# Local attention's scores, turns and outputs reordered onto separate banks, and the latent heads' rotated scores taken over all 128 rows

**Trace summary.** The page is one execution under the profiler, slowest core; times in us unless marked ns, Lnnn a source line. Parts: engine busy times, 40 slices in busy tenths (PEclk is TensorE's granted clock), DMA queues, the critical chain, the costliest instruction groups (busy, mean ns, idle before and its releaser), DMA issues.

```text
span 2064.0 us, 27110 instructions
## 1 busy us (share of the span) xinstructions
PE 1973.5 (96%) x9952; PEld 1442.4 (70%) x9952; DVE 1426.0 (69%) x3051; ACT 474.1 (23%) x998; POOL 918.1 (44%) x661
## 2 busy tenths in 40 slices
PE   7999999999979999999989999999999999999995
PEld 6888876878747985688876666666666666666563
DVE  3673024333362656647999999899989989987767
ACT  4122223133562325732222010100101010010100
POOL 4354432427443653423534555454555544453332
PEclk9999999999989999999999999999999999999998
DMA  9565422515301321114448999999999999999997
GB/s 248 163 219 197 144 91 92 187 58 173 91 2 44 103 66 52 42 62 156 131 175 363 417 422 422 422 421 420 417 420 416 417 417 418 409 420 421 411 422 241
DMA packets 92625, 527.05 MB, mean 255 GB/s; under 512 B 10048, under 2 KB 14576, under 8 KB 42992
## 3 DMA queue, kind: packets, MB, share of 16 engines
q1 hardware_dynamic: 49680, 246.95, 32.3%
q0 software_dynamic: 37440, 270.55, 32.1%
q10 hardware_dynamic: 5408, 8.34, 2.0%
HBM read 518.46 MB, written 7.34 MB: 255 GB/s over the span
## 4 chain that ended last, share of the span: by engine, by line
PE 39%; DMA 28%; DVE 21%; POOL 5%; issue 4%; ACT 2%; SPq 0%; DVEq 0%; POOLq 0%; ACTq 0%
PE ps L837 28%; DMA work<-in_peer_uv,consts 14%; DMA ring<-in_peer_uv,consts 13%; DVE tables L2072 3%; POOL work L2642 2%; POOL ring L2642 2%; DVE work L2047 2%; DVE ring L2047 2%; PE ps L924 2%; PE ps L866 2%; PE ps L788 1%; PE ps L913 1%; DVE hT L2072 1%; PE ps L1114 1%; ACT work L2270 1%
## 5 line engine op out<-in xcount | busy, mean ns | idle before, releaser
L1247 PE MATMUL ps<-work,tmp 128*128 128x512 f32 x1008 | 450.0, 600 | 24.1 <-DVE tmp L2097 24.0
L1222 PE MATMUL ps<-hT,work 128*128 128x256 f32 x2048 | 465.9, 382 | 0.0
L1222 PEld LDWEIGHTS ps<-hT,work 128*128 128x128 f32 x2048 | 385.2, 190 | 75.8 <-issue 29.6
L2553 POOL TENSOR_TENSOR w_lo<-ring,w_hi 128x1024 fp32r<-128x1024 f32 (+2 forms) x116 | 275.2, 2380 | 349.1 <-ACT w_hi L2165 349.0
L1247 PEld LDWEIGHTS ps<-work,tmp 128*128 128x128 f32 x1008 | 190.9, 192 | 250.0 <-issue 215.3
L2642 POOL DMA_INDIRECT work<-in_peer_uv,consts x128 | 233.0, 1820 | 265.0 <-DVE tables L2072 216.6
L2642 POOL DMA_INDIRECT ring<-in_peer_uv,consts x128 | 235.3, 1838 | 253.2 <-DVE tables L2072 227.2
L2165 ACT ACTIVATE w_hi<-ring 128x1024 fp32r<-128x1024 f32 (+2 forms) x116 | 120.5, 1041 | 374.7 <-PE ps L837 263.9
L2047 DVE CUSTOM_DVE_ANT_0 ring<-ring,tables 128x1024 f32<-128x1024 f32 x128 | 155.4, 1222 | 46.7 <-DMA ring<-in_peer_uv,consts 44.7
L2047 DVE CUSTOM_DVE_ANT_0 work<-work,tables 128x1024 f32<-128x1024 f32 x128 | 155.2, 1222 | 43.6 <-DMA work<-in_peer_uv,consts 43.1
L837 PE MATMUL ps<-w_hi,x_hi 128*128 128x512 f32 (+2 forms) x480 | 183.7, 383 | 1.1 <-DVE tmp L1595 1.1
(11 more groups left out here) (353 smaller groups left out, 3080.2 us busy)
## 6 DMA issues: line engine op xcount, KB each, us to landing
work<-in_u_steps SPq DMA_DIRECT2D x64, 1024.0 KB
work<-in_peer_v SPq DMA_DIRECT2D x64, 1024.0 KB
ring<-in_a_w_in SPq DMA_DIRECT2D x48, 512.0 KB, 4.4
ring<-in_ada_w SPq DMA_DIRECT2D x48, 512.0 KB, 5.0
ring<-in_peer_w_q SPq DMA_DIRECT2D x32, 512.0 KB, 3.5
ring<-in_a_w_out SPq DMA_DIRECT2D x16, 512.0 KB, 4.1
ring<-in_b_w_in SPq DMA_DIRECT2D x16, 512.0 KB, 4.2
ring<-in_c_in SPq DMA_DIRECT2D x12, 512.0 KB, 3.8
```

The source lines that it names most:

```text
L1222: mm = pe.matmul(ps[:, 4 + s, j * DT:(j + 1) * DT], u_ring[:, s, j, k, :], hT[:, k, GATHERED * P:T], start=(k == 0), stop=(k == KD - 1))
L1247: mm = pe.matmul(ps[:, 2 * t + half, :], tmp[:, s, j * DT + t * P:j * DT + (t + 1) * P], v_ring[:, s, j, half * BANK:(half + 1) * BANK], s ...
L2553: pool.tensor_tensor(w_lo[q % NPIECE][:, 0:n], ring[:, at:at + n], w_hi[q % NPIECE][:, 0:n], ALU.subtract).then_inc(w_split, 1)
```

**Timings so far.**

- median of 3 executions: 2065.94 us (2065.33 to 2066.59)
- the profiled execution's own time: 2065.84 us
- its span: 2064.0 us
- TensorE busy: 1973.5 us, 96%
- VectorE, GpSimd, ScalarE busy: 1426.0, 918.1, 474.1 us
- chain that ended last: PE 39%, DMA 28%, DVE 21%, POOL 5%, issue 4%, ACT 2%

**Task.**

```python
# local attention
scores = jnp.einsum('bnqkgd,bnjkd->bnkgqj', q, k_band).astype(jnp.float32)
scores = scores * (SWA_HEAD_DIM ** -0.5) + bias[None, None]
...
p = jnp.exp(scores - m)
p = p / (jnp.sum(p, axis=-1, keepdims=True) + jnp.exp(sink - m))
o = jnp.einsum('bnkgqj,bnjkd->bnqkgd', p.astype(v_band.dtype), v_band)
o = o.reshape(b, s, SWA_Q_WIDTH) * jax.nn.silu(gate)
return x + o @ w_out
...
# latent attention: q_pe and k_pe are 64 wide
k_m = jnp.concatenate([k_nope, jnp.broadcast_to(k_pe, (B, MLA_HEADS, S, MLA_ROPE))], axis=-1)
q_m = jnp.concatenate([q_nope, q_pe], axis=-1)
out_m = causal_attention((q_m,), (k_m,), (1.0,), v_m, MLA_QK ** -0.5)
```

**Change tried.** The local unit's score jobs run in the order 2, 3, 0, 1; the turned probabilities have all four `near` banks, and the outputs move to `far[0]` and `far[1]`. VectorE and TensorE take a unit's scores first and its turned copies after them. The low parts of query blocks 0 and 1 come together, ahead of the last unit's reciprocal sums, and ScalarE makes their high parts one after the other. The second half of `b_out` runs its last two of four weight pieces tile by tile. The rotated key is kept in two copies, each with the other 64 rows zeroed by a 0/1 scale column, and the rotated score is taken over 128 rows; ScalarE makes the copies once the rotations are done.

```diff
@@ -30,6 +30,7 @@
 SWA_JOBS = SWA_H // SWA_KV // 2
 SWA_PT, SWA_OUT = 3, 5
 SWA_BUFFERS = 3
+SWA_ORDER = (2, 3, 0, 1)
 MLA_H, NOPE, ROPE = 4, 128, 64
 Q_LAT, KV_LAT = 384, 256
 DIFF_H = 4
@@ -185,25 +186,20 @@
     for t in range(NT):
         jobs.put(near[t], "b_in", 3, t)
     for v in range(2, SWA_UNITS + SWA_PT - 1):
-        for i in range(SWA_JOBS):
-            if v < SWA_UNITS:
-                jobs.put(far[i], "swa_s", v, i)
-            if i % 2 and v >= SWA_PT:
-                for c in range(2):
-                    jobs.put(near[c], "swa_pT", v - SWA_PT, i - 1 + c)
-        if v >= SWA_OUT and v % 2:
-            for half in range(2):
-                jobs.put(near[2 + half], "swa_o", (v - SWA_OUT) // 2, half)
+        for i in SWA_ORDER if v < SWA_UNITS else ():
+            jobs.put(far[i], "swa_s", v, i)
+        for i in range(SWA_JOBS) if v >= SWA_PT else ():
+            jobs.put(near[i], "swa_pT", v - SWA_PT, i)
+        for half in range(2) if v >= SWA_OUT and v % 2 else ():
+            jobs.put(far[half], "swa_o", (v - SWA_OUT) // 2, half)
     for t in range(NT):
-        if t == 1:
-            for i in range(SWA_JOBS):
-                jobs.put(near[i], "swa_pT", SWA_UNITS - 1, i)
-        if t == 2:
-            for half in range(2):
-                jobs.put(near[2 + half], "swa_o", NT - 1, half)
-        jobs.put(far[t], "b_out", 0, t)
+        for i in range(SWA_JOBS) if t == 1 else ():
+            jobs.put(near[i], "swa_pT", SWA_UNITS - 1, i)
+        for half in range(2) if t == 2 else ():
+            jobs.put(near[half], "swa_o", NT - 1, half)
+        jobs.put(far[(t + 2) % NT], "b_out", 0, t)
     for t in range(NT):
-        jobs.put(near[t], "b_out", 1, t)
+        jobs.put(near[(t + 2) % NT], "b_out", 1, t)
     jobs.skip(NT)
     for k in range(KD):
         jobs.add("xT_c", k)
@@ -396,6 +392,7 @@
         modcol = sb("modcol", [P, 6, KD])
         csil = sb("csil", [P, KD])
         lam = sb("lam", [P, 8])
+        own_rows = sb("own_rows", [P, 2])
 
         astat = consts[:, NROWS + 2 * NT * HALF + P:].rearrange("p (a n) -> p a n", n=16)
 
@@ -470,7 +467,7 @@
         c_dq, c_dk, c_dv = W(8192, NT, 512), W(10240, NT, 512), W(12288, NT, 512)
         c_dqr, c_dkr, c_kper = W(0, NT, 512), W(2048, NT, 512), W(7168, NT, 2, ROPE)
         c_qlT, c_kvlT = W(14336, 3, T), W(15872, 2, T)
-        c_kpeT, c_qdT, c_kdT = W(16896, T), W(17920, DIFF_H, T), W(19968, DIFF_H, T)
+        c_kpeT, c_qdT, c_kdT = [W(16896, T), spare[:]], W(17920, DIFF_H, T), W(19968, DIFF_H, T)
         c_qn, c_qr, c_kn, c_v = W(4096, NT, 512), W(6144, NT, 256), W(8192, NT, 512), W(10240, NT, 512)
         c_qnT, c_knT = W(22016, MLA_H, T), W(14336, MLA_H, T)
         c_qrT = [W(16384, T), W(17408, T)]
@@ -999,12 +996,10 @@
                     swa_scores(v, i)
             swa_input(3)
             for v in range(2, SWA_UNITS + SWA_PT - 1):
-                for i in range(0, SWA_JOBS, 2):
-                    if v < SWA_UNITS:
-                        swa_scores(v, i)
-                    if v >= SWA_PT:
-                        swa_turned(v - SWA_PT, i)
-                        swa_turned(v - SWA_PT, i + 1)
+                for i in SWA_ORDER[::2] if v < SWA_UNITS else ():
+                    swa_scores(v, i)
+                for i in range(SWA_JOBS) if v >= SWA_PT else ():
+                    swa_turned(v - SWA_PT, i)
                 if v >= SWA_OUT and v % 2:
                     swa_output((v - SWA_OUT) // 2)
 
@@ -1020,7 +1015,8 @@
 
             for half in range(2):
                 project([("b_out", half, t) for t in range(NT)], [("b_out", half, p) for p in range(4)],
-                        (o_hi["b_out"], o_lo["b_out"], 0), True, BANK, tile_major=4 if half == 0 else 0, ahead=last_tile)
+                        (o_hi["b_out"], o_lo["b_out"], 0), True, BANK, tile_major=4 if half == 0 else 2,
+                        ahead=last_tile if half == 0 else lambda t: None)
 
 
             stream_transposes("xT_c", c_xn, 2)
@@ -1061,8 +1057,7 @@
                         drained(pe, "qrT", h // 2)
                         o = start("att_s", n, 0)
                         pe.matmul(o[:, 0:N], c_qnT[:, h, q], c_knT[:, h, 0:N], start=True, stop=False)
-                        rows_ = slice(h % 2 * ROPE, (h % 2 + 1) * ROPE)
-                        mm = pe.matmul(o[:, 0:N], c_qrT[h // 2][rows_, q], c_kpeT[rows_, 0:N], start=False, stop=True)
+                        mm = pe.matmul(o[:, 0:N], c_qrT[h // 2][:, q], c_kpeT[h % 2][:, 0:N], start=False, stop=True)
                         end(mm, "att_s", n, 0)
                     else:
                         drained(pe, "qdT", h)
@@ -1565,18 +1560,17 @@
             for v in range(SWA_UNITS + SWA_PT + 1):
                 if v == 2:
                     swa_sum(1)
-                for i in range(SWA_JOBS):
-                    if v < SWA_UNITS:
+                if v < SWA_UNITS:
+                    for i in range(SWA_JOBS) if v < 2 else SWA_ORDER:
                         swa_reduce(v, i)
-                    if i % 2 and SWA_PT <= v < SWA_UNITS + SWA_PT:
-                        swa_keep(v - SWA_PT, i - 1)
-                if v < SWA_UNITS:
                     swa_limits(v)
+                for i in range(0, SWA_JOBS, 2) if SWA_PT <= v < SWA_UNITS + SWA_PT else ():
+                    swa_keep(v - SWA_PT, i)
+                if v == SWA_UNITS:
+                    for half in range(4):
+                        swa_low(half // 2, half % 2)
                 if 1 <= v <= SWA_UNITS and v != 2:
                     swa_sum(v - 1)
-                if SWA_UNITS <= v <= SWA_UNITS + 1:
-                    for half in range(2):
-                        swa_low(v - SWA_UNITS, half)
                 if v >= SWA_OUT and v % 2:
                     q = (v - SWA_OUT) // 2
                     for half in range(2):
@@ -2303,8 +2297,8 @@
                     swa_exps(v)
                 if v == SWA_UNITS:
                     gated_high(0)
+                    gated_high(1)
                 if v == SWA_UNITS + 1:
-                    gated_high(1)
                     gated_high(2)
             gated_high(3)
             high_parts(split_at["c_in", 0, 0] + 2)
@@ -2343,7 +2337,10 @@
                 o = full(act, "kdT", h)
                 taken(act.activation(c_kdT[:, h, :], o, ACT.Copy), "kdT", h)
             o = full(act, "kpeT", 0)
-            taken(act.activation(c_kpeT[:], o, ACT.Copy), "kpeT", 0)
+            act.wait_ge(made, 6)
+            act.wait_ge(rope_done, 2)
+            act.activation(c_kpeT[0], o, ACT.Copy, scale=own_rows[:, 0:1])
+            taken(act.activation(c_kpeT[1], o, ACT.Copy, scale=own_rows[:, 1:2]), "kpeT", 0)
             n_units = len(att_units)
             for n in range(n_units + ATT_LAG):
                 if n < n_units:
@@ -2514,7 +2511,12 @@
         def _(pool):
             pool.memset(ones[:], 1.0).then_inc(made, 1)
             pool.memset(minus_half[:], -0.5).then_inc(made, 1)
-            pool.wait_ge(made, 2)
+            for half in range(2):
+                pool.wait_ge(made, 2 + 2 * half)
+                pool.memset(own_rows[half * ROPE:(half + 1) * ROPE, half:half + 1], 1.0).then_inc(made, 1)
+                pool.wait_ge(made, 3 + 2 * half)
+                pool.memset(own_rows[(1 - half) * ROPE:(2 - half) * ROPE, half:half + 1], 0.0).then_inc(made, 1)
+            pool.wait_ge(made, 6)
 
             def rsqrt(ss, ms, r, n, width, ms_sem, ms_at, r_sem):
```

**Forecast.** The prediction took TensorE to bound the kernel, with waits in its order in local attention. Savings of 9, 3.5 and 3 us sum to 15.5: 2065.9 - 15.5 = 2050.4, say 2051 us, within 2044.5 to 2058.5.

**Effect.** The edit saved 1.1% of the run time.

| | before | after |
|---|---|---|
| median | 2065.94 us (2064.87 to 2068.53, 5 runs) | 2043.55 us (2040.96 to 2043.98, 5 runs) |
| ratio | | 0.9889, 95% interval 0.9878 to 0.9901 |
| span of the profiled execution | 2064.0 us | 2042.2 us |
| TensorE busy | 1973.5 us | 1960.7 us |
| VectorE, GpSimd, ScalarE busy | 1426.0, 918.1, 474.1 us | 1429.3, 916.6, 473.9 us |

The kernel is 22.4 us faster, 1.1%.

What follows compares the result with a forecast made beforehand.

Steps and rivals of the forecast that it cites:

- TensorE's order waits for others, and neither ScalarE nor VectorE fills the stretch: Local attention, 60 us: TensorE idle 12.8 us at granted clock 0.86; ScalarE busy only 35.9 us, VectorE 38.2.
- About 9 us of the 12.8 idle and 5 slow ones come back: Local attention: about 9 us saved out of TensorE's 12.8 us idle and 5 us lost to the low clock together.
- A floor: Local attention: a turn of scores, exponentials and gating on the outputs' banks, now shared with scores, was kept as remaining time.
- The largest wait stands behind two low parts of 4.25 us, and taking them ahead removes it: Local attention: 4.65 us wait for VectorE's copy behind two low parts; these now go ahead of GpSimd's last multiplication.
- In the tail of b_out 3.5 us saved, as only the last tile's work is left: Second half of b_out: 7.5 us from first transposes to first result read becomes some 4 us, 3.5 us saved.
- Entering and leaving the half height costs 0.11 to 0.25 us in each of 16 latent units, 3 us in all: Latent attention: scores over 128 rows instead of 64 avoid 1.8 to 4 us of switching, taken as 3 us saved.
- The second key copy was rightly put off the path: Latent attention: making the second copy of the rotated key was claimed to be off the path; no size given.
- Everything behind it passes the gain on: Rest of the kernel: bound by TensorE, it should pass on the whole 15.5 us.
- The three terms: Savings forecast: local attention 9 us, tail of b_out 3.5 us, latent attention's half height 3 us.

**Why the prediction was right in direction and too small.**

**The main cause.** The kernel became 22.4 us faster (2065.94 to 2043.55), and most of it is one thing: a unit's four turned probabilities got a PSUM bank each, instead of two banks used twice. With the turns alone put back on two banks the kernel took 2060.0 us, 16.5 us slower than changed; local attention then took 58.3 us, 3 us more than before the change, so the banks' own share of the 22.4 is local attention's 14.1. With the banks kept and both orders of before restored, of scores and turns and of low parts and sums, the kernel took 2040.8 us. The outputs' new place and the score jobs' new order were in both of these kernels; what four banks would bring without them was not measured. TensorE works in order, so a turn that waits for a copy out of its bank holds up the scores and outputs behind it; before, its turns waited 12.9 us in all for such copies, after 0.2 us.

The Trainium skill, "Perfetto Trace Analysis", section Matmuls, asks that independent groups rotate through different PSUM banks so that the evacuation of one overlaps the next. The trace agrees: where two banks were used twice, TensorE waited those 12.9 us.

**"TensorE's order waits for others, and neither ScalarE nor VectorE fills the stretch": right.** 13.6 of 55.25 us were idle, and the granted clock was 0.85.

**"About 9 us of the 12.8 idle and 5 slow ones come back" in local attention: this step failed, in its size.** The traces show 14.1 us: 7.7 of idle time and 6.4 of busy time. A floor had been kept for a cycle of scores, exponentials and gating on the banks that outputs and scores now share, without working it out. It cost one wait of 2.1 us for the gating, and with the old order of scores and turns not even that. The real floor lay lower: in 41.1 us ScalarE, TensorE and VectorE were each busy for 35.0 to 35.3, and with the old orders on the new banks the stretch took 39.1 us. The slow work was sized too low as well, at 5 us: the stretch's products took 41.7 us before and 34.8 us at a granted clock of 1.00 (new banks, old orders), which makes 6.9 us, of which 6.4 came back. Before the change, TensorE was granted half speed (1.2 of 2.4 GHz) behind its longest wait of 4.65 us, which ended at 609.57 us, and full speed again from 613.3 us on. Windows view of the kernel before:

```profile
609.00:613.30 4.30, 3.73 (x14) 2.18 (x16) 1.78 (x3) 1.63 (x3) 0.00 (x0) 0.51 0.00 0
```

Without those waits the stretch kept a granted clock of 0.96, and 1.00 with the old orders; each us of waiting taken away here gave back nearly another of slow work (7.7 and 6.4).

The Trainium skill, "TensorE: Matmul & The Clock Gate", Part 1, calls half speed the state after idleness and full speed that of sustained work. The trace agrees, with a granted clock of 0.51 behind the longest wait and 1.00 in the kernel whose longest wait in this stretch was 1.2 us.

**"The largest wait stands behind two low parts of 4.25 us, and taking them ahead removes it": half right.** The wait did stand behind them. But with the low parts put back late, and four banks kept, the kernel took 2042.6 us, no slower, though a pair of them again took 4.17 us beside GpSimd's multiplication. The slow low parts hurt only through the bank that a turn waited for. Moving them was not needed, and it was not enough either: with the low parts early and the turns on two banks the same turns still waited 3.2 us.

**"In the tail of b_out 3.5 us saved, as only the last tile's work is left": nearly right in size, partly by luck.** 7.5 us from the first transposes to their first use became 4.4, and the stretch 3.0 us shorter. With the tile split put back, 1.3 us of that stayed: the 30 transposes took 3.50 us at full clock, not 4.84 us at 0.67. The split itself is worth about 1.7 us, half of the forecast; the rest is the granted clock, which the forecast did not have, and whose cause here is open.

**"Entering and leaving the half height costs 0.11 to 0.25 us in each of 16 latent units, 3 us in all": this step failed too, in its size.** They saved 5.1 us, and with the half-height score put back all of it was gone (83.3 us for the stretch, as before). A unit over 512 keys fell from 2.01 to 1.72 us, and the other lengths by the same 0.29, 4.6 us in 16 units; 0.5 us are not told apart. The 0.11 us compared a half-height pair (1.06 us) with a full-height one (0.95 us) that was itself lengthened by the switch behind it: a full-height pair with no switch takes 0.86 us. The upper figure, 0.25, rested on no row, and the measured 0.29 lies above it too. The second key copy was rightly put off the path: from the first use of `xT_c` to the first differential score it is 122.6 us before and after.

The Trainium skill, "TensorEngine Tiling (Array Packing)", section Key Properties, says that changing the tiling mode drains TensorE. The trace shows no drain as such; it agrees in that going to half height and back cost 0.29 us a unit, the same for short and long products.

**"Everything behind it passes the gain on": right.** Outside the three stretches the spans differ by 0.5 us.

The three terms were 9, 3.5 and 3, sum 15.5; the traces show 14.1, 3.0 and 5.1, sum 22.2. The range of 2044.5 to 2058.5 us missed the 2043.55 because the two shortfalls, 5.1 and 2.1 us, both lay on the same side and the tail fell only 0.5 us short of its term: a floor for local attention that no row had been read for, and a comparison with a pair that carried part of the cost itself.

**What to carry to other kernels.**

Where an in-order TensorE shows waits of a product for the copy out of a bank, count the banks that one round of work reuses within itself and give each job of the round its own before reordering anything: here that carried local attention's gain (with the outputs moved, and the scores reordered, to make room), and both other reorderings could have been left out. When waits break up a stretch, read its granted clock, and count the busy time that will shrink with the waits beside the idle time. A half-height product between full-height ones should be priced against a full-height pair with no switch beside it; zero rows that keep one height can be cheaper.

**What the runs showed of the hardware that was not expected.**

- Going from 128-row to 64-row products and back cost 0.29 us per latent unit, whatever the length of the product (128 to 512 columns); part of it shows in the full-height pair ahead (0.95 us instead of 0.86).
- Two products over the two halves of the rows ran side by side: in the differential units two products over 512 keys (four instructions) took 1.13 us, where one half-height product of a latent unit (two instructions) took 1.12.
- VectorE's pair of 128x512 subtractions took 4.17 us beside GpSimd's 3.60 us multiplication and 1.28 us in the same kernel without it, and the kernel was no slower for it.
